# Recurrent heads: VectorE's level products of the next head moved ahead of the variance of the present one

### What is the reference?

```python
def step(S, xs):
    qc, kc, vc, lc = xs
    b = jnp.cumsum(lc, axis=2)
    o_inter = jnp.einsum('bhcd,bhde->bhce', qc * jnp.exp(b), S)
    diff = b[:, :, :, None, :] - b[:, :, None, :, :]
    dec = jnp.exp(jnp.where(mask[:, :, None], diff, -jnp.inf))
    att = jnp.einsum('bhtd,bhsd,bhtsd->bhts', qc, kc, dec)
    o = o_inter + jnp.einsum('bhts,bhse->bhte', att, vc)
    ...

def head_rms_norm(o, g):
    return o * lax.rsqrt(jnp.mean(o * o, axis=-1, keepdims=True) + EPS) * g.astype(jnp.float32)
```

### What does the change do?

QE of head h+1 (piece 3 of the gates) is written on VectorE ahead of the wait for ssum and ahead of the variance of head h, where it was behind the variance. TensorE gets a wait for the variance of head h-1 before the level products of head h, which overwrite the bank that the variance reads.

```diff
@@ hgrn_head on TensorE
                 pe.wait_ge(GV.sem, GV.before(h + 1))
+                if h:
+                    pe.wait_ge(HV.sem, HV.at("var", h - 1))
                 for c, banks in enumerate(((0, 1), (3, 4))):
@@ hgrn_head on VectorE
                 attention_scale(h)
                 if more:
                     hgrn_gates(h + 1, 2)
+                    hgrn_gates(h + 1, 3)
                 else:
                     sample_shares()
 
                 dve.wait_ge(HP.sem, HP.at("ssum", h))
                 v.tensor_scalar(hvar[:, :], m[0][:, 0:TOK], 1.0 / P, EPS, ALU.mult, ALU.add).then_inc(HV.sem, HV.one("var"))
-                if more:
-                    hgrn_gates(h + 1, 3)
                 dve.wait_ge(HA.sem, HA.at("rough", h))
                 refine(t1[:, :], hvar[:, :], t2[:, :], root_a[:, :], HV, ("n1", "n2", "rstd"), h)
```

### Where does the old version spend its time?

The page is one execution under the profiler, slowest core; times in us unless marked ns, Lnnn a source line. Parts: engine busy times, 40 slices in busy tenths (PEclk is TensorE's granted clock), DMA queues, the critical chain, the costliest instruction groups (busy, mean ns, idle before and its releaser), DMA issues.

```text
span 2973.7 us, 68329 instructions
## 1 busy us (share of the span) xinstructions
PE 2811.6 (95%) x22433; PEld 2647.1 (89%) x22433; DVE 2042.8 (69%) x5743; ACT 1488.0 (50%) x2942; POOL 145.2 (5%) x278
## 2 busy tenths in 40 slices
PE   7999987889999999999999999998899999999997
PEld 6789874448999999999999888887899999999997
DVE  4799997775676776576566656665567777657656
ACT  4445623334577554454454445454567655445444
POOL 0122122220000000000000000000000000000000
PEclk9999988888999999999999999998999999999999
DMA  5699988886555555555565656565455555555554
GB/s 207 233 337 363 350 291 315 322 343 213 173 183 184 183 178 183 178 182 189 167 189 188 226 191 220 191 208 191 146 170 176 185 182 178 183 183 181 185 169 135
DMA packets 181632, 628.09 MB, mean 211 GB/s; under 512 B 19568, under 2 KB 40448, under 8 KB 177136
## 3 DMA queue, kind: packets, MB, share of 16 engines
q1 hardware_dynamic: 135056, 449.74, 45.0%
q0 software_dynamic: 37952, 138.98, 12.7%
q10 hardware_dynamic: 8480, 37.59, 3.5%
HBM read 597.50 MB, written 28.73 MB: 211 GB/s over the span
## 4 chain that ended last, share of the span: by engine, by line
PE 76%; DVE 15%; DMA 3%; issue 3%; ACT 2%; ACTq 0%; DVEq 0%; POOLq 0%; SPq 0%; POOL 0%
PE stream L508 23%; PE stream L509 23%; PE stream L510 22%; DVE kring L1347 5%; DVE wlo L1221 3%; DMA kring<-in_cache_k 2%; PE stream L584 1%; PE mix L634 1%; PE mix L735 1%; DMA vring<-in_cache_v 1%; PE mix L742 1%; PE mix L702 0%; DVE QE L1411 0%; DMA raw<-in_w_even_in 0%; DVE r L1550 0%
## 5 line engine op out<-in xcount | busy, mean ns | idle before, releaser
L872 ACT ACTIVATE whi<-raw 128x512 fp32r<-128x512 f32 (+1 forms) x1640 | 983.1, 619 | 891.4 <-PE stream L510 794.9
L1221 DVE TENSOR_TENSOR wlo<-raw,whi 128x512 fp32r<-128x512 f32 (+1 forms) x1640 | 1061.6, 678 | 513.5 <-ACT whi L872 497.4
L508 PE MATMUL stream<-hB_hi,whi 128*128 128x264 f32 x2816 | 800.2, 284 | 2.5 <-DVE ab L1288 2.5
L509 PE MATMUL stream<-hB_lo,whi 128*128 128x264 f32 x2816 | 798.5, 284 | 0.0
L510 PE MATMUL stream<-hB_hi,wlo 128*128 128x264 f32 x2816 | 798.0, 283 | 0.0
L508 PE MATMUL stream<-hA_hi,whi 128*128 128x264 f32 x2464 | 718.5, 292 | 50.6 <-DVE wlo L1221 25.8
L509 PE MATMUL stream<-hA_lo,whi 128*128 128x264 f32 x2464 | 704.4, 286 | 0.0
L510 PE MATMUL stream<-hA_hi,wlo 128*128 128x264 f32 x2464 | 703.9, 286 | 0.0
L508 PEld LDWEIGHTS stream<-hA_hi,whi 128*128 128x128 f32 x2464 | 470.5, 191 | 78.4 <-issue 34.6
L508 PEld LDWEIGHTS stream<-hB_hi,whi 128*128 128x128 f32 x2816 | 531.0, 189 | 3.0 <-DVE wlo L1221 2.9
L509 PEld LDWEIGHTS stream<-hB_lo,whi 128*128 128x128 f32 x2816 | 531.4, 189 | 0.1
(11 more groups left out here) (309 smaller groups left out, 2710.1 us busy)
## 6 DMA issues: line engine op xcount, KB each, us to landing
raw<-in_w_f_in SPq DMA_DIRECT2D x352, 512.0 KB, 3.3
kring<-in_cache_k POOLq DMA_DIRECT2D x128, 512.0 KB, 6.3
raw<-in_w_f_o SPq DMA_DIRECT2D x128, 512.0 KB, 3.2
raw<-in_w_odd_in SPq DMA_DIRECT2D x128, 512.0 KB, 3.9
raw<-in_w_even_in SPq DMA_DIRECT2D x112, 512.0 KB, 6.4
vring<-in_cache_v POOLq DMA_DIRECT2D x92, 512.0 KB, 6.5
raw<-in_w_f_o SPq DMA_DIRECT2D x64, 384.0 KB, 3.5
v_spare<-in_cache_v POOLq DMA_DIRECT2D x36, 512.0 KB, 6.4
```

The source lines that it names most:

```text
L508: mm(bank, hi, p.src[0][:, kt, :], start=first, stop=False)
L509: mm(bank, hi, p.src[1][:, kt, :], start=False, stop=False)
L872: A(whi[:, 4 * j + k, 0:n], raw[:, 4 * j + k, 0:n], ACT.Copy).then_inc(hi_done, 1)
L1221: v.tensor_tensor(wlo[:, 4 * j + k, 0:n], raw[:, 4 * j + k, 0:n], whi[:, 4 * j + k, 0:n].bitcast(F32), ALU.subtract).then_inc(lo_done, 1)
```

### How fast was the old version?

| what | value |
|---|---|
| median of 3 runs | 2980.44 us (2974.52 to 2989.17) |
| profiled execution, its own time | 2975.31 us |
| profiled execution, span | 2973.7 us |
| TensorE busy in the span | 2811.6 us |
| VectorE busy in the span | 2042.8 us |
| ScalarE busy in the span | 1488.0 us |
| QE multiplications (L1411) | 8, of 1747 to 1750 ns, starting from 452.7 to 654.6 us |
| variances (L1461) | 8, of 431 to 434 ns, starting from 479.7 to 682.8 us |

### What was predicted before the run?

The prediction took VectorE and what it releases to bound the head's end. Five heads losing 0.55 us and two 0.95 us gave 4.7 us, most of it reaching the end as +4.5 us: 2985 us, between 2976 and 2993.

### Faster or slower?

Change in run time: +0.33%.

| what | before | after |
|---|---|---|
| median of 20 runs each | 2974.73 us (2970.10 to 2989.17) | 2985.55 us (2980.64 to 2989.43) |
| profiled execution, its own time | 2975.31 us | 2989.43 us |
| its span | 2973.7 us | 2987.8 us |
| TensorE busy in the span | 2811.6 us | 2823.8 us |
| VectorE busy in the span | 2042.8 us | 2044.3 us |

The changed kernel is slower: ratio 1.0033, 95% interval 1.0025 to 1.0041, which is 9.8 us; the medians differ by 10.8 us. The profiled execution of the changed kernel was the longest of its 20 runs, so the two traces differ by 14.1 us where the medians differ by 10.8 us; sizes read from the traces are to be taken with that in mind.

What follows compares the result with a forecast made beforehand.

Steps and rivals of the forecast that it cites:

- VectorE's idle time before the variance is no room for QE, since QE's input is ready only just before it: VectorE before the variance: of 46.1 us idle over eight heads, nearly all precedes QE's input, ready 0.46 us before the variance.
- QE goes ahead, the variance starts when it ends, and Ln and Exp follow with nothing to hide behind: Head's end: QE's 1.67 us stops covering Ln and Exp; the refinement starts at about 570.4 instead of 569.84 us.
- Five heads lose 0.55 us and two 0.95 us, 4.7 us in all: Start of the refinement in seven heads: five later by 0.55 us, two by nearly 0.95 us, 4.7 us together.
- Most of that reaches the end, +4.5 us: Refinement on the chain: most of the 4.7 us delay was expected to reach the kernel's end, +4.5 us.
- The new wait on TensorE costs nothing: TensorE's wait for a variance that ends about 1.3 us before the refinement is over: should cost nothing.
- The other side, transfers that swallow the delay: Value pages' transfers set the pace; TensorE gets QE up to 0.5 us earlier in seven heads: about 2977 us, no separate chance.
- The time, 2985 us: Whole kernel: 2985 us, between 2976 and 2993; chance 0.92 of staying within 0.5%.

### Why was the prediction right in direction and range, and too small in size?

The kernel became 10.8 us slower by the medians (2974.73 to 2985.55 us; ratio 1.0033, 1.0025 to 1.0041). The main cause is in two parts. VectorE's QE multiplication (the level products of the next head), moved ahead of the variance, no longer covers ScalarE's Ln and Exp, so the refinement of the reciprocal root starts later, 4.4 us over seven heads in the traces. The larger part is TensorE's clock. With the delay TensorE's idle time before the state matmul grows, from 25.5 to 31.6 us over eight heads, and its granted clock stands at 0.50 (1.2 GHz) for longer, 78.5 instead of 58.0 us from the first state matmul to the end of the stage. The stretch from the state matmul to the output matmul took 9.01 or 9.02 us in seven of eight heads after the change and 6.4 to 9.0 us before. With TensorE kept busy in the gap by 14 added matmuls per head it took 4.77 us in all eight heads of the kernel before and in five of the changed kernel's, and the changed kernel ended at 2967.99 us, 17.6 us lower.

- *VectorE's idle time before the variance is no room for QE, since QE's input is ready only just before it.* Right. After the change VectorE waits 48.9 us for the exponential of the levels ahead of QE, where it waited 46.1 us for the sum of squares ahead of the variance.
- *QE goes ahead, the variance starts when it ends, and Ln and Exp follow with nothing to hide behind.* Right: QE at 573.73, variance at 575.41, Ln at 575.87, Exp at 576.33, refinement at 576.78 us. The variance to the refinement takes 1.37 us, where I had put 1.4.
- *Five heads lose 0.55 us and two 0.95 us, 4.7 us in all.* The sum was near, 4.4 us measured; the heads are otherwise: 0.96, 0.76, 0.96, 0.61, 0.57, 0.95 and, in the one whose variance had come 1.50 us behind the exponential, a gain of 0.44 us. I had read that spread from a sum of waits over five heads instead of from the heads.
- *Most of that reaches the end, +4.5 us.* This is the step that failed. It passed the delay on one for one and took the rest of the head as fixed. The delay did reach the end, and brought more with it: 7.5 us in the profiled pair between the state matmul and the end of the levels' exponential, with another 1.9 us there in the first head, ahead of anything that the change touches; by the medians about 6.4 us (10.8 - 4.4). What the sum left out is TensorE's longer idle time before the state matmul and the lower clock of the matmuls behind it. A delay of another kind does the same: with the old order and one VectorE multiplication added per head, the way from the levels' exponential to the refinement grew by 2.8 us, the stage by 8.6 us and the kernel by 7.1 us (2975.24 to 2982.37). Neither the clock nor TensorE's gap stood in the sum, although the kernel before shows heads at both levels.
- *The new wait on TensorE costs nothing.* Right: alone in the kernel before it gave 2974.32 against 2975.24 us. The reason given, a variance that ends 1.3 us before the refinement is over, was misjudged in size: after the change the variance ends at 575.84 us and the third and last step of the refinement at 578.14, 2.3 us later.
- *The other side, transfers that swallow the delay.* It didn't come. Its half a microsecond by which TensorE gets QE sooner was also small for the head that it was read from, where QE had started 0.9 us behind the end of the exponential (568.18 - 567.29). TensorE's waits for value pages did shrink (8.2 to 4.8 us for the ring's pages, 2.4 to 0.4 us for the spare ones), but that lengthened the gap before the state matmul and didn't shorten the head.
- *The time, 2985 us.* It was met to 0.6 us by luck: the median that it started from, 2980.44 us of three runs, lies 5.7 us above that of the 20 runs, and the forecast step of 4.5 us was 6.3 us smaller than the measured one; the two errors nearly cancel.

What stays open: why one head of the kernel before drops to the lower clock earlier than another. Idle times of 3.25 and 3.17 us stand before stretches of 9.01 us, one of 4.42 us before a stretch of 7.99 us, so the length of the gap alone doesn't tell it. The direct part of 4.4 us was read from the traces, and no run isolates it; against the trace of the kernel before with only the new wait it comes to 3.2 us (21.55 - 18.40).

The Trainium skill, "TensorE: Matmul & The Clock Gate", Part 1, says that the throttled clock is the default and that activity releases it; the traces agree, with 0.50 from 588 to 596 us after an idle time of 4.47 us and 1.00 again from 598 us, after TensorE had been at work since 587.74 us. The same section says that the monitor's window runs freely against the kernel; that would fit heads that differ with like gaps, and no run here shows it.

### What carries over to other kernels?

Before moving an operation ahead of a wait, find when its input is ready: idle time that ends just after that moment has no room, and an operation that covers the latency of another engine leaves a hole when it goes. Where TensorE idles for some microseconds in a repeated stage, a delay elsewhere may cost more than itself, since it also decides at which clock the matmuls after the gap run; read the granted clock of several heads, not of one. Idle time of TensorE can be filled with matmuls on constants, if they fit: 14 per head took 10.0 us off the kernel before, and 28 added 17.4 us. A forecast that adds a step to a median of three runs should carry the error of that median too: here it was 5.7 us, more than the step.

### What did the runs show of the hardware?

- In the changed kernel the clock was still granted at 1.00 through most of an idle gap and fell shortly before the work began again: the gap ran from about 583.3 to 587.74 us, the windows read 1.00 at 584 to 586 and 0.84 at 586 to 588. In the kernel before a gap that ended at 580.79 us was followed by 1.00 up to 582 and by 0.50 in 584 to 586, with TensorE busy all of those 2 us.
- From the state matmul to the output matmul the same matmuls took 9.01 us at 0.50 and 4.77 us at 1.00, a factor of 1.89, in heads without a wait for a value page.
- The changed kernel's heads fell into step: their periods, from qdec to qdec, are 32.04, 30.56, 30.63, 30.67, 30.70, 30.72 and 30.71 us, where those of the kernel before vary from 27.10 to 29.82 us. The old order with a delay ran into the same pace: 29.02, 29.11, 30.22, 30.45, 30.53, 30.67, 30.70 us. In the changed kernel the pieces of a late head stand still, the one from state to output matmul at 9.01 us with the clock at 0.50 all through it: 6.92 + 9.01 + 2.54 + 5.12 + 3.08 + 4.04 is 30.71 us. Why the clock then falls at the same point of every head, neither trace tells.
